# A four-layer block stack on 8 cores: squares summed by VectorE ahead of TensorE in the odd layers, with a rearranged first layer and a pooling input without its shift

### Which function is being tuned?

```python
def _rmsnorm(x, g):
    y = xf * lax.rsqrt(jnp.mean(xf * xf, axis=-1, keepdims=True) + EPS)
    return (y * g.astype(jnp.float32)).astype(x.dtype)
...
for i in range(DEPTH):
    sh1, sc1, g1, sh2, sc2, g2 = _adaln(c, w_ada[i], b_ada[i])
    h = _rmsnorm(x, norm_mix[i]) * (1 + sc1) + sh1
    if i % N_MIXERS == 0:      # windows 2, 4, 8, 16: mean of the window, minus h; then w_grp, scale, w_out
        out = _pool_mixer(h_ext, pool_valid, pool_w_grp[j], pool_scale[j], pool_w_out[j])
        new_pool.append(h_ext[:, -POOL_BUF:])
    else:
        out, v = _gmlp_mixer(h, gmlp_w_in[j], ...)
    x = x + g1 * out
    h = _rmsnorm(x, norm_ffn[i]) * (1 + sc2) + sh2
    ff = (jax.nn.silu(h @ ffn_w_gate[i]) * (h @ ffn_w_up[i])) @ ffn_w_down[i]
    x = x + g2 * ff
return _rmsnorm(x, norm_final), ...
```

### What was edited?

- In layers 1 and 3 the squares of both norms are written in f32 into a ring of five buffers; VectorE adds four chunks into one, writing the last sum in bf16, and TensorE multiplies two such sums with the matrix of 1/1024.
- In layers 0 and 2 the mixer's norm writes its scaled value straight into `hT`, without the shift, which the pooled mean minus the row itself cancels; the last rows and the samples still get it. The head of a window is a scan over 16 zeroed columns.
- Layer 0 has its own order of steps: scale tiles of adaLN first, shift tiles after, blocks interleaved by hand; the residual's blocks and the pooling weights are loaded in another order. The later adaLN tiles are spread over the feed-forward part in other numbers.

```diff
+def added(key):
+    return key != "fin" and key[0] % 2 == 1
...
+    ada_order = {0: [4, 5, 6, 7, 0, 1, 2, 3] + list(range(8, 24))}
...
-    def norm_a(key, lo=0.0):
-        return lambda b: [(squares(key)(b), 8, lo, 0.8), (sums(key)(b), 8, lo + 0.2 * (1.0 - lo), 1.0)]
+    def norm_a(key):
+        def units(b):
+            middle = [(adds(key)(b), 8, 0.1, 0.9)] if added(key) else []
+            return [(squares(key)(b), 8, 0.0, 0.8)] + middle + [(sums(key)(b), 8, 0.2, 1.0)]
...
+            if i % 2 == 0 and wh == 0:
+                return [(root(b), 1, 0.0, 0.02), (scaled(b), 8, 0.08, 0.95)]
...
-                ada_ahead(i + 1, 3 if t % 3 else 2)
+                ada_ahead(i + 1, 2 if t in (3, 7) else 4 if i == 0 and t < 6 else 3)
...
+    def first_layer():
+        n_a, n_b, pools = norm_a((0, 0)), norm_b(0, 0), pool(0)
+        out, f_a, f_b, g0, g1 = outproj(0), norm_a((0, 1)), norm_b(0, 1), gates(0, 0), gates(0, 1)
+        ada_pop(1)
+        weave(n_a(0))
+        ada_pop(3)
+        weave(n_b(0) + [(ada_part(0, 1), 1, 0.9, 1.0)])
+        weave(pools(0) + within(n_a(1), 0.3, 1.0))
+        p.fold_scale(0)
+        ada_pop(3)
+        weave(within(n_b(1), 0.0, 0.4) + within(pools(1), 0.4, 1.0) + within(n_a(2), 0.3, 1.0))
+        weave([(samples(0), 1, 0.0, 0.0)] + within(n_b(2), 0.0, 0.4) + within(pools(2), 0.4, 1.0)
+              + [(fold(0), 4, 0.2, 0.9)])
+        weave(out(0) + n_a(3) + [(ada_part(0, 2), 2, 0.8, 1.0)])
+        weave(out(1) + within(f_a(0), 0.0, 0.6) + within(n_b(3), 0.0, 0.4) + within(pools(3), 0.4, 1.0) + within(n_a(4), 0.6, 1.0)
+              + [(ada_part(0, 5), 5, 0.1, 1.0)])
...
-    ada_pop(8)
...
-            weave(norm_a((0, 0))(0))
-            weave(norm_b(0, 0)(0))
-            p.fold_scale(0)
-            weave(pool(0)(0) + [(fold(0), 4, 0.0, 0.7)])
-            weave(norm_a((0, 0))(1))
-            held = {0: 0, 1: 0, 2: 1, 3: 2, 4: 2}
-            stages = [norm_a((0, 0), 0.6), lambda b: norm_b(0, 0)(b) if b else [], lambda b: pool(0)(b) if b else [],
-                      outproj(0), norm_a((0, 1)), norm_b(0, 1, 0.5), gates(0, 0, 0.6), gates(0, 1)]
-            pipeline(stages, lambda k, b: max(k + b + held[b] - 2, 0), (2, 3, 4))
+            first_layer()
...
-    arena = sb("arena", [128, 3584 + NHIST], F32)
+    arena = sb("arena", [128, 4608], F32)
...
+    wide = [tmp[:, 0, :], tmp[:, 1, :], tmp[:, 2, :], arena[:, 3584:4096], arena[:, 4096:4608]]
...
         def norm_sum(key, b, c):
+            if added(key) and c % 4 < 3:
+                return
+            n, first = blocks[b].n, 3 if added(key) else 0
...
-            ins = pe.matmul(ps[:, p, 0:n], ones_m[:, :], sq[:, q, 0:n], start=c == 0, stop=c == 7)
+            ins = pe.matmul(ps[:, p, 0:n], ones_m[:, :], sq[:, q, 0:n], start=c == first, stop=c == 7)
...
+        def wide_square(key, b, c):
+            n, i = blocks[b].n, key[0]
+            q = wide_ring.take(("norm", key, b, c), ((sg.add_new, (key, b, c if c % 4 else c + 3)),), keep=c % 4 == 0)
...
+            act.activation(out=wide[q][:, 0:n], in_=xb[b][:, c, :], func=AF.Square).then_inc(
+                *sg.sq_new.up("norm", key, b, c))
...
+        def norm_add(key, b, c):          # VectorE
+            if c % 4 == 0:
+                return
...
+            if c % 4 < 3:
+                dve.tensor_tensor(out=total[:, 0:n], in0=total[:, 0:n], in1=term[:, 0:n],
+                                  op=ALU.add).then_inc(*sg.add_new.up(key, b, c))
+                return
...
+            dve.tensor_tensor(out=sq[:, sq_ring.place.get(("norm", key, b, c), 0), 0:n], in0=total[:, 0:n],
+                              in1=term[:, 0:n], op=ALU.add).then_inc(*sg.add_new.up(key, b, c))
...
+            if pool_mix(i, wh):          # VectorE, norm_scale of an even layer's mixer
...
+                dve.scalar_tensor_tensor(out=hT[:, c, blk.p0:blk.p0 + blk.n_p], in0=xb[b][:, c, blk.off:blk.n],
+                                         scalar=A[:, 0:1], in1=rstd[:, r, blk.off:blk.n], op0=ALU.mult,
+                                         op1=ALU.mult).then_inc(*sg.z_new.up(i, wh, c, b))
+                return
...
             if i == 0:
-                w.wait_ge(*sg.slot_in[plan.slot.get(("ada", 0, 3), 0)].at(("ada", 0, 3)))
-            sync.dma_start(out=arena[:, 0:2048], in_=grp_d[i // 2]).then_inc(*sg.grp_in.up(i, by=16))
+                x_late(1, ("ada", 0, 5))
+                w.wait_ge(*sg.slot_in[plan.slot.get(("ada", 0, 7), 0)].at(("ada", 0, 7)))
+            sync.dma_start(out=grp32(i), in_=grp_d[i // 2]).then_inc(*sg.grp_in.up(i, by=16))
```

More of the change, by code:

```diff
@@ L87, in __init__, with take @@
         self.kept = set()
-    def take(self, owner, freed, n=1, keep=False):
+    def take(self, owner, freed, n=1, keep=False, upto=None):
         if owner in self.place:
             return self.place[owner]
-        fit = [p for p in range(0, self.n - n + 1, n) if not any(p + q in self.kept for q in range(n))]
+        fit = [p for p in range(0, (upto or self.n) - n + 1, n) if not any(p + q in self.kept for q in range(n))]
         assert fit, "no buffer is free for %s beside %s" % (owner, [self.owner[q] for q in self.kept])
@@ L130 @@
     norm_square: Callable = skip
+    norm_add: Callable = skip
     norm_sum: Callable = skip
@@ L139 @@
     sample_row: Callable = skip
+    sample_shift: Callable = skip
     sample_pool: Callable = skip
@@ L243, in walk @@
     early = [("out", 0, t) for t in range(4)] + [("ada", 0, t) for t in range(8, 20)]
-    early += [("gate", 0, 0), ("up", 0, 0)] + [("ada", 0, t) for t in range(20, 24)]
-    early += [("gate", 0, 1), ("up", 0, 1)]
+    early += [("gate", 0, 0), ("up", 0, 0), ("gate", 0, 1), ("up", 0, 1)]
     def ada_pop(n=1):
         for _ in range(n):
-            i, t = ada["layer"], ada["next"]
+            i, turn = ada["layer"], ada["next"]
             if i >= cfg.DEPTH:
                 return
+            t = ada_order.get(i, range(24))[turn]
             load(("ada", i, t))
@@ L258, in ada_pop @@
                 p.ada_scale(i, 1)
-            ada["layer"], ada["next"] = (i + 1, 0) if t == 23 else (i, t + 1)
+            ada["layer"], ada["next"] = (i + 1, 0) if turn == 23 else (i, turn + 1)
     def ada_need(i, m):
-        while ada["layer"] < cfg.DEPTH and (ada["layer"], ada["next"]) <= (i, 4 * m + 3):
+        last = list(ada_order.get(i, range(24))).index(4 * m + 3)
+        while ada["layer"] < cfg.DEPTH and (ada["layer"], ada["next"]) <= (i, last):
             ada_pop()
@@ L272, in ada_part, with pipeline, within @@
             yield
[L274 to L279, removed]
+    def pipeline(stages):
+        for step in range(len(stages) + len(order) - 1):
             parts = []
             for k in reversed(range(len(stages))):
[L282 to L286, removed]
+                if 0 <= step - k < len(order):
+                    parts += stages[k](order[step - k])
             weave(parts)
+    def within(parts, lo, hi):
+        return [(units, n, lo + a * (hi - lo), lo + z * (hi - lo)) for units, n, a, z in parts]
     def each(n, lo=0.0, hi=1.0):
@@ L313, in sums, with adds, units, norm_b @@
         return units
-    def norm_a(key, lo=0.0):
-        return lambda b: [(squares(key)(b), 8, lo, 0.8), (sums(key)(b), 8, lo + 0.2 * (1.0 - lo), 1.0)]
-    def norm_b(i, wh, lo=0.0):
+    def adds(key):
+        def units(b):
+            if (key, b) not in begun:
+                for c in range(8):
+                    p.norm_add(key, b, c)
+                    yield
+        return units
+    def norm_a(key):
+        def units(b):
+            middle = [(adds(key)(b), 8, 0.1, 0.9)] if added(key) else []
+            return [(squares(key)(b), 8, 0.0, 0.8)] + middle + [(sums(key)(b), 8, 0.2, 1.0)]
+        return units
+    def norm_b(i, wh):
         def root(b):
@@ L383, in units, with samples @@
                 yield
[L384 to L388, removed]
+        return each(10, 0.0, 0.9)(units)
+    def samples(i):
+        ada_need(i, 0)
+        p.sample_shift(i)
+        p.sample_row(i)
+        p.sample_pool(i)
+        yield
     def v_rows(i):
@@ L471, in units @@
                 yield
-        return lambda b: [(units(b), 4, lo if b == order[0] else 0.0, 1.0)]
+        return each(4)(units)
     def ffn(i):
@@ L509, in later @@
         return []
+    def first_layer():
[14 more added lines that the diff above has]
+              + [(ada_part(0, 5), 5, 0.1, 1.0)])
+        weave(out(2) + f_a(1) + within(f_b(0), 0.0, 0.5) + within(n_b(4), 0.1, 0.5) + within(pools(4), 0.5, 1.0)
+              + [(ada_part(0, 1), 1, 0.0, 0.0)] + within(g0(0), 0.6, 1.0))
+        weave(out(3) + f_a(2) + within(f_b(1), 0.0, 0.55) + within(g1(0), 0.1, 0.5) + within(g0(1), 0.6, 1.0))
+        weave(out(4) + f_a(3) + within(f_b(2), 0.0, 0.5) + within(g1(1), 0.0, 0.5) + within(g0(2), 0.5, 1.0))
+        weave(within(g1(2), 0.0, 0.5) + f_a(4) + within(f_b(3), 0.0, 0.5) + within(g0(3), 0.5, 1.0))
```

(120 more changed lines are left out.)

68 lines of the change are left out of this document (34 added, 34 removed).

### Where does the old version spend its time?

The page is one execution under the profiler, slowest core; times in us unless marked ns, Lnnn a source line. Parts: engine busy times, 40 slices in busy tenths (PEclk is TensorE's granted clock), DMA queues, the critical chain, the costliest instruction groups (busy, mean ns, idle before and its releaser), DMA issues.

```text
span 2646.5 us, 44007 instructions; the slowest of 8 cores (2634.8 to 2646.5 us)
## 1 busy us (share of the span) xinstructions
PE 2484.8 (94%) x15860; PEld 1434.2 (54%) x15860; DVE 1185.0 (45%) x2416; ACT 748.5 (28%) x1405; POOL 137.9 (5%) x264
## 2 busy tenths in 40 slices
PE   2689999999999999999987999999999999999998
PEld 1345555455665555555533555555566655555554
DVE  2773332324776524223279524223277653322427
ACT  2574101012532710110155710110154163011014
POOL 1000000000000000000100000000100000000000
PEclk9889999999999999999988999999999999999999
DMA  9834426244014142541411232531411231122103
GB/s 199 169 76 80 73 41 99 46 72 72 12 21 82 33 72 45 99 73 33 86 28 26 49 72 42 102 74 33 82 33 25 41 56 34 32 49 43 38 9 129
DMA packets 47090, 163.79 MB, mean 62 GB/s; under 512 B 4864, under 2 KB 11136, under 8 KB 45952
## 3 DMA queue, kind: packets, MB, share of 16 engines
q0 software_dynamic: 37440, 136.33, 29.6%
q1 hardware_dynamic: 9440, 24.64, 2.9%
HBM read 288.42 MB, written 10.68 MB: 113 GB/s over the span
## 4 chain that ended last, share of the span: by engine, by line
PE 86%; DVE 5%; DMA 3%; ACT 3%; issue 2%; DVEq 0%; POOL 0%; ACTq 0%; POOLq 0%
PE ps L1011 23%; PE ps L1017 23%; PE ps L1029 22%; PE ps L1002 6%; PE ps L954 4%; PE ps L987 4%; DMA wsl<-t_ada 2%; PE ps L904 2%; DVE tmp L1224 1%; PE ps L892 1%; DVE arena L1299 1%; DVE wk L1375 1%; DMA wsl<-t_down 1%; DVE xT L1239 1%; ACT sq L1077 0%
## 5 line engine op out<-in xcount | busy, mean ns | idle before, releaser
L1011 PE MATMUL ps<-hT,wsl 128*128 128x512 bf16 (+3 forms) x3520 | 687.1, 338 | 1.6 <-ACT hT L1106 1.2
L1017 PE MATMUL ps<-hT,wsl 128*128 128x512 bf16 (+3 forms) x3520 | 686.1, 338 | 0.0
L1029 PE MATMUL ps<-wk,wsl 128*128 128x512 bf16 (+3 forms) x3520 | 647.1, 342 | 16.0 <-DMA wsl<-t_down 14.5
L1416 DVE TENSOR_TENSOR wk<-ps,sq 128x512 bf16<-128x512 f32 (+3 forms) x440 | 257.7, 588 | 899.6 <-PE ps L1017 856.3
L1152 ACT ACTIVATE sq<-ps 128x512 bf16<-128x512 f32 (+3 forms) x440 | 224.3, 513 | 1375.4 <-PE ps L1011 1366.5
L1239 DVE SCALAR_TENSOR_TENSOR xT<-ps,mod,xT 128x512 f32<-128x512 f32 (+2 forms) x640 | 409.9, 641 | 299.7 <-PE ps L1029 240.0
L1029 PEld LDWEIGHTS ps<-wk,wsl 128*128 128x128 bf16 x3520 | 347.2, 99 | 292.5 <-issue 27.5
L1017 PEld LDWEIGHTS ps<-hT,wsl 128*128 128x128 bf16 x3520 | 344.2, 98 | 269.8
L1011 PEld LDWEIGHTS ps<-hT,wsl 128*128 128x128 bf16 x3520 | 342.6, 98 | 269.2 <-issue 3.2
L1002 PE MATMUL ps<-wk,wsl 128*128 128x512 bf16 (+3 forms) x1280 | 253.9, 345 | 8.9 <-DVE wk L1318 8.7
L1077 ACT ACTIVATE sq<-xT 128x512 bf16<-128x512 f32 (+3 forms) x360 | 184.7, 537 | 183.9 <-PE ps L904 127.1
(11 more groups left out here) (72 smaller groups left out, 773.4 us busy)
## 6 DMA issues: line engine op xcount, KB each, us to landing
wsl<-t_ada POOLq DMA_DIRECT2D x96, 512.0 KB, 11.8
wsl<-t_gate POOLq DMA_DIRECT2D x44, 512.0 KB, 7.3
wsl<-t_up POOLq DMA_DIRECT2D x44, 512.0 KB, 9.3
wsl<-t_down POOLq DMA_DIRECT2D x44, 512.0 KB, 10.1
wsl<-t_out POOLq DMA_DIRECT2D x16, 512.0 KB, 10.4
xT<-xt SPq DMA_DIRECT2D x2, 2048.0 KB, 14.7
wsl<-t_v POOLq DMA_DIRECT2D x8, 512.0 KB, 10.0
wsl<-t_u POOLq DMA_DIRECT2D x8, 512.0 KB, 8.6
```

The costliest lines, as they stand in the source:

```text
L1011: ins = pe.matmul(ps[:, pg, 0:n], wcols(("gate", i, t))[:, k, fc * 128:(fc + 1) * 128], hT[:, k, span(b)], start=k == 0, stop=k == 7)
L1017: ins = pe.matmul(ps[:, pu, 0:n], wcols(("up", i, t))[:, k, fc * 128:(fc + 1) * 128], hT[:, k, span(b)], start=k == 0, stop=k == 7)
L1029: ins = pe.matmul(ps[:, p, 0:n], wrows(tile)[:, kk % 2, oc * 128:(oc + 1) * 128], wk[:, kk, span(b)], start=kk == 0, stop=kk == nk - 1)
L1416: dve.tensor_tensor(out=wk[:, wc, span(b)], in0=ps[:, banks.place.get(("up", i, t, fc, b), 0), 0:n], in1=sq[:, sq_ring.place.get(("silu", ...
```

### How fast was the old version?

| | |
|---|---|
| median of 3 runs | 2649.77 us (2646.73 to 2874.47) |
| the profiled execution's own time | 2648.11 us |
| its span on the slowest core | 2646.5 us |
| TensorE busy | 2484.8 us, 94% |
| VectorE busy | 1185.0 us, 45% |
| ScalarE busy | 748.5 us, 28% |
| chain that ended last | PE 86%, DVE 5%, DMA 3%, ACT 3%, issue 2% |

### Faster or slower?

The kernel now needs 0.81% less time.

The changed kernel takes 2630.23 us (median of 5 runs, lowest 2625.16) against 2649.77 us (median of 5, lowest 2646.73): a ratio of 0.9919, 95% interval 0.9897 to 0.9942, so about 21 us or 0.8% faster. The time lies just above the predicted range. The profiled execution took 2625.78 us, its slowest core's span is 2624.2 us.

A forecast was written before the change was run, and what follows sets the result against it. The prediction took TensorE to bound layers 1 and 3, transfers the start of layer 0, and VectorE layer 2's pooling. Its terms summed as 2650 - 30 - 25 - 6 = 2589 us, range 2550 to 2630.

The forecast's parts named there:

- 30 us of gain in layers 1 and 3: Norms of layers 1 and 3: 120 fewer sums on nearly always busy TensorE, less delays from VectorE's additions, gain 30 us net.
- 25 in layer 0: Start of layer 0: shorter waits for adaLN tiles and closer-woven blocks return 25 of about 74 us idle.
- 6 in layer 2: Layer 2's pooling: without shifts ScalarE's squares come sooner, VectorE's scans remain; gain 6 us.
- 117.4 x 120/360 = 39 us of a saturated engine: Four of the nine norms keep a quarter of their sums, so 120 of 360 go, 39 us of TensorE.
- that mostly fits ... I take 30 us net: Layers 1 and 3: VectorE, at 44.6 of 60 us, mostly has room for the additions but drains are delayed; 30 us net.
- the bound of 77: VectorE in layers 1 and 3: 120 f32 additions at 0.64 us each, at most 77 us, 15 to 20 per norm.
- its strongest rival: Layers 1 and 3: VectorE's in-order queue holds TensorE, leaving some 10 us; chance of within 2% overall 0.38.
- The 2622 us: Whole kernel if VectorE's queue holds TensorE and the start stays transfer-bound: some 10 and 15 us left, about 2622 us.
- The first transfer wait: Layer 0's start: the first norm waits for four scale tiles, not eight, which could halve the 37.1 us wait.
- the bytes stay: Layer 0's start: the bytes to transfer stay, one reason to take only 25 of about 74 us idle.

### Why was the prediction wrong?

The prediction was 2589 us, from 30 us of gain in layers 1 and 3, 25 in layer 0 and 6 in layer 2. The direction was right, the gain is about 21 us and not 61, and its parts are different ones: layer 0 brought about 22 us, the new numbers of adaLN tiles, which had no term, about 20, layer 2 nothing, and layers 1 and 3 lost about 21. That the time came within 0.3 us of the range is luck: a miss of some 51 us in layers 1 and 3 was partly covered by those 20 us.

**The main cause of the small gain: the additions on VectorE cost about 21 us where they were to save 30.** With all eight sums of squares of a norm put back on TensorE (a sum is a matmul with the matrix of 1/1024), and the rest of the change kept, the kernel took 2604.85 us (ratio 0.9829) instead of 2630.23 (0.9919). The failed step is "117.4 x 120/360 = 39 us of a saturated engine", which took the busy time of 120 sums as time saved, followed by "that mostly fits ... I take 30 us net", which let VectorE's 120 additions cost 9 us. It failed in three places:

- *The price of a matmul.* 39 us took the profile's busy time divided by the count, 0.33 us for one sum. Matmuls overlap: eight output products in a row, of a mean of 0.35 us by the page after, take 1.46 us for 384 columns, 0.18 each. With the additions made but TensorE's sums not waiting for them, 30 sums fewer in a second norm shortened TensorE's work by about 4.8 us (its two stretches from 60.2 and 75.8 us to 57.9 and 74.6, with 1.3 us of idle left), 0.16 us each. By this estimate 120 are worth about 19 us of TensorE's work, half of what was booked, and only 10.5 us of it came out as time: in the first norms, where TensorE idles 13 of 171 us for other engines, 60 sums fewer brought 3.3 us. The Trainium skill says (Trainium Kernel Development and Optimization, Performance Expectations) that matmul busy time is a bad measure of how close a kernel is to its roofline, since matmuls are pipelined; this trace agrees, 0.16 against 0.33 us.
- *The wait.* The sums depended on ScalarE alone; now they depend on the end of a chain of additions in VectorE's in-order queue, in which gate multiplications that wait for Silu, scalings and residual updates stand between the additions. TensorE takes its matmuls in order too, so it stood before the sums for 29.3 us by the profile after, up to 3.6 us at a time. Around the second norms TensorE had no wait before; after, it waited 8.7 us there in layer 1 and 9.1 us in layer 3, and the first two gate tiles took 81.5 and 86.4 us in place of 75.8. With the same additions made but not waited for, they took 74.6 us. Over layers 1 and 3 the wait cost 20.4 us on core 1, and 18.7 to 22.9 on three other cores.
- *The load.* The additions measure 0.58 us on average, some 70 us in all, within the bound of 77 that was given. In the second norms they do fit: made beside all eight sums, and read by nobody, they left those stretches at 60.2 and 76 us. In the first norms, where VectorE was busy 124 of 167 us already, they cost 10.8 us, about what the 120 missing matmuls brought with the wait taken away (10.5 us).

The eight output products of the first point, and what TensorE waited for around layer 3's second norm (after, core 1):

```profile
840.71 1.46 PE L1055 MATMUL ps<-wk,wsl 128*128 128x384 bf16 x8
```
```profile
PE ps L957 <- DVE sq L1284: 9.1, 6, 3.5
```

The prediction named this mechanism as its strongest rival, with 10 us of gain left in layers 1 and 3; it was worse than that. The 2622 us that it gave for this case is not the sum of its terms: 2650 less 10 and 15 is 2625, and 2619 with layer 2's 6.

**Layer 0: near in size, its parts not shown.** 25 us were forecast, 21.8 came, up to the first gate product. The first transfer wait went from 37.1 to 23.5 us, nearly as forecast. But of the 74 us that TensorE idled in the first 132 us only 14 came back, and the start still hangs on transfers: the 16 DMA engines are busy 0.97 of the time up to the first gate product, against 0.87 before. The forecast that "the bytes stay" did not hold for this stretch: 20 of layer 0's 24 adaLN tiles of 512 KB are now fetched ahead of the first gate product, and the other four after it. No run separates the order of the tiles, the weaving of the blocks and these four tiles, so what each is worth stays open, and the near hit may be luck too.

**Layer 2: nothing came of 6 us.** The stretch of its norm and scans got shorter by 9.8 us and the next one longer by 9.3. TensorE waited 27.0 us for ScalarE's squares there before; after, it waits 6.1 us for squares but 20.5 us for VectorE's residual updates (between 1283 and 1425 us on core 1):

```profile
PE ps L1055 <- DVE xT L1367: 10.5, 7, 3.3
PE ps L1082 <- DVE xT L1367: 7.9, 5, 2.8
PE ps L957 <- ACT sq L1139: 6.1, 3, 3.3
PE ps L957 <- DVE xT L1367: 2.1, 2, 1.3
```

Over the two stretches ScalarE's work fell from 72.9 to 48.5 us, but VectorE's stayed at 120 of 140 us, and in the second it is busy 66.8 of 68.1 us (57.3 of 58.8 before). So VectorE seems to bound this layer's mixer, and relief on ScalarE only changed the name of the wait; no run tests layer 2 alone.

**A step that was left out:** the new numbers of adaLN tiles in the feed-forward part. With the old numbers put back alone the kernel took 2650.16 us (ratio 1.0005 to the kernel before), so they carry about 20 us. The profile before showed the price: its down products (of the feed-forward's last projection) waited 14.5 us for their weight tiles, once in each of layers 0, 1 and 2, at the second of three groups. Ahead of this group two adaLN tiles are queued now in place of three, and the waits are gone.

### What carries over to other kernels?

Price a matmul that is taken away from a dense engine by a run of such matmuls (length over number), not by its mean duration; even that is an upper bound where the engine also waits for others. Before moving part of a sum to another engine, follow what then stands ahead of the last piece in that engine's queue: here a consumer that takes its work in order stood behind the whole queue, even though both engines had room on average. And read every line of a diff for its transfers: the smallest edit here, which changed how many tiles are fetched ahead of a deadline, brought as much as the whole change.

### What was not expected of the hardware?

An f32 addition of 128 x 512 from SBUF into bf16 or f32 took 0.68 to 0.69 us here, nearly as much as a scaling by a tensor and a scalar (0.74 us). The Trainium skill gives 691 ns for an fp32 addition of two tensors at N = 512 (VectorE: DVE Perf Modes, the section on the TRN2 errata), and the trace agrees. Short waits of TensorE can come with a loss that is longer than they are: in layer 3's first two gate tiles TensorE was busy 78.92 of 87 us at a mean granted clock of 0.94, and the work took 10.6 us more than before although 18 sums fewer lay in it. The clock was at 0.50, the lower level of 1.2 GHz, for 3.4 us from 2137.3 and for 6.8 us from 2154.4; the first began 1 us after a wait of 2.2 us for a sum, the second inside one of 3.5 us. At half speed these 10.2 us lost about 5.1 (an estimate), and the other 5.5 are much what layer 1 lost: there, with much the same waits, this core's clock stayed at 1.00 and the work took 5.7 us more. So the waits alone do not decide it, and no run shows what does. With the sums back on TensorE and no wait there, the clock was 1.00 in these tiles.

```profile
2109.00:2196.00 87.00, 78.92 (x451) 45.01 (x450) 45.43 (x85) 51.77 (x91) 3.50 (x7) 0.94 0.21 37
```
